# Placing the SBUF buffers of a long chain of float32 layers at fixed remainders

### Which function is being tuned?

```python
def first_block(x, mem, ...):
    f = swiglu(rms_norm(h, ffn1_pre_norm), ffn1_w_gate, ffn1_w_up, ffn1_w_down)
    h = h + 0.5 * rms_norm(f, ffn1_post_norm)
    mixed = hybrid_mixer(rms_norm(h, mix_pre_norm), w_in, ...)      # attention and gated delta rule
    h = h + rms_norm(mixed @ w_out, mix_post_norm)
    h = h + rms_norm(memory_cross_attention(...), mem_post_norm)
    f = swiglu(rms_norm(h, ffn2_pre_norm), ffn2_w_gate, ffn2_w_up, ffn2_w_down)
    return h + 0.5 * rms_norm(f, ffn2_post_norm)

def second_block(x, p, ...):
    for i in range(2):
        h = h + 0.5 * swiglu_2(rmsnorm(h, ffn1_norm[i]), ffn1_wg[i], ffn1_wu[i], ffn1_wd[i])
        h = h + hybrid_mixer_2(rmsnorm(h, mix_norm[i]), w_in[i], ...)   # short convolution and a scan
        h = h + 0.5 * swiglu_2(rmsnorm(h, ffn2_norm[i]), ffn2_wg[i], ffn2_wu[i], ffn2_wd[i])
        h = h + sigmoid(rmsnorm(h, ple_norm[i]) @ ple_w_gate[i]) * (p[i] @ ple_w_proj[i])
    return rmsnorm(h, final_norm)
```

### What was edited?

Every buffer starts at a multiple of 64 bytes of a partition. The buffers w_hi and w_lo start at a multiple of 512, and the hi and lo parts of every Split 256 bytes past a multiple of 512. A gap buffer that nothing uses fills the room in between. No instruction is added or removed.

```diff
+BANK, OPERAND_AT = 512, 256
...
 class Split:
     def __init__(self, k, name, tiles, stack=None, width=T):
-        self.hi = k.sb(name + "_hi", [P, tiles, width], F32R, stack)
-        self.lo = k.sb(name + "_lo", [P, tiles, width], F32R, stack)
+        self.hi = k.sb(name + "_hi", [P, tiles, width], F32R, stack, BANK, OPERAND_AT)
+        self.lo = k.sb(name + "_lo", [P, tiles, width], F32R, stack, BANK, OPERAND_AT)
...
-        self.w_hi = [self.sb(f"w_hi{i}", [P, CE], F32R) for i in range(SPLIT)]
-        self.w_lo = [self.sb(f"w_lo{i}", [P, CE], F32R) for i in range(SPLIT)]
+        self.w_hi = [self.sb(f"w_hi{i}", [P, CE], F32R, None, BANK) for i in range(SPLIT)]
+        self.w_lo = [self.sb(f"w_lo{i}", [P, CE], F32R, None, BANK) for i in range(SPLIT)]
...
-    def sb(self, name, shape, dtype=F32, stack=None):
-        return (stack or self.ctx).enter_context(self.nc.sbuf_tensor(name, shape, dtype))
+    def sb(self, name, shape, dtype=F32, stack=None, line=64, at=0):
+
+        stack = stack or self.ctx
+        start = -(-self.nc.sbuf_base // 32) * 32
+        if (at - start) % line:
+            stack.enter_context(self.nc.sbuf_tensor(name + "_gap", [P, (at - start) % line // 4], F32))
+        return stack.enter_context(self.nc.sbuf_tensor(name, shape, dtype))
```

### What does the profiler show before the change?

One profiled execution on the slowest core, in us unless ns is written; L12 is line 12 of the kernel. 1 busy time (PEld: TensorE's weight loads), 2 busy tenths in 40 slices (PEclk: granted clock), 3 DMA queues, 4 the chain that ended last, 5 costly groups with the idle time before them and its releaser, 6 DMA issues.

```text
span 2435.6 us, 42627 instructions
## 1 busy us (share of the span) xinstructions
PE 2278.2 (94%) x18610; PEld 2223.5 (91%) x18610; DVE 1600.2 (66%) x2250; ACT 1195.6 (49%) x1521; POOL 6.1 (0%) x12
## 2 busy tenths in 40 slices
PE   7998889888998999998998999999999989999997
PEld 7998789687998999998998999999999889899996
DVE  6655775465664665577777666576557787766655
ACT  5444533354544444555556544455454455654443
POOL 0000000000000000000000000000000000000000
PEclk9998899898999999999999999999999999999998
DMA  7653422243565465454344555555645543455652
GB/s 215 200 187 117 120 88 70 69 139 104 182 199 165 148 199 186 146 171 147 113 142 153 186 185 187 173 163 185 198 148 166 155 129 120 150 182 173 194 183 87
DMA packets 261673, 379.21 MB, mean 156 GB/s; under 512 B 11536, under 2 KB 146704, under 8 KB 261360
## 3 DMA queue, kind: packets, MB, share of 16 engines
q1 hardware_dynamic: 260880, 373.69, 48.4%
q0 software_dynamic: 608, 2.82, 0.3%
HBM read 375.42 MB, written 1.05 MB: 155 GB/s over the span
## 4 chain that ended last, share of the span: by engine, by line
PE 69%; DVE 20%; ACT 8%; issue 2%; DMA 1%; ACTq 0%; SPq 0%; DVEq 0%
PE acc L1026 62%; DVE w_lo L1432 7%; PE small L1026 6%; ACT w_hi L2139 2%; ACT squares L2160 1%; DVE m_x L1524 1%; DVE squares L1452 1%; DVE m_decay L2028 1%; DVE m_bc L1524 1%; ACT xn_hi L2152 1%; DVE m_conv_out L1524 1%; DVE m_conv_in L1876 0%; DMA w_raw<-w_in_dram 0%; DVE h L1485 0%; ACT m_x L2197 0%
## 5 line engine op out<-in xcount | busy, mean ns | idle before, releaser
L1432 DVE TENSOR_TENSOR w_lo<-w_raw,w_hi 128x1024 fp32r<-128x1024 f32 x708 | 852.7, 1223 | 527.2 <-ACT w_hi L2139 526.4
L1026 PE MATMUL acc<-xn_hi,w_hi 128*128 128x256 f32 x3648 | 1049.0, 288 | 52.6 <-DVE w_lo L1432 43.4
L1026 PE MATMUL acc<-xn_lo,w_hi 128*128 128x256 f32 x3648 | 1028.9, 282 | 0.0
L1026 PE MATMUL acc<-xn_hi,w_lo 128*128 128x256 f32 x3648 | 1027.8, 282 | 0.0
L2139 ACT CAST w_hi<-w_raw 128x1024 fp32r<-128x1024 f32 x708 | 724.1, 1046 | 469.0 <-PE acc L1026 451.2
L1026 PEld LDWEIGHTS acc<-xn_hi,w_hi 128*128 128x128 f32 x3648 | 703.0, 193 | 63.1 <-DVE w_lo L1432 47.7
L1026 PEld LDWEIGHTS acc<-xn_lo,w_hi 128*128 128x128 f32 x3648 | 705.4, 193 | 3.4 <-issue 2.7
L1026 PEld LDWEIGHTS acc<-xn_hi,w_lo 128*128 128x128 f32 x3648 | 701.8, 192 | 0.0
L1026 PE MATMUL acc<-g_hidden_hi,w_lo 128*128 128x256 f32 x704 | 199.3, 283 | 0.0
L1026 PE MATMUL acc<-g_hidden_hi,w_hi 128*128 128x256 f32 x704 | 199.3, 283 | 0.0
L1026 PE MATMUL acc<-g_hidden_lo,w_hi 128*128 128x256 f32 x704 | 199.3, 283 | 0.0
(11 more groups left out here) (368 smaller groups left out, 3037.2 us busy)
## 6 DMA issues: line engine op xcount, KB each, us to landing
w_raw<-w_in_dram SPq DMA_DIRECT2D x188, 512.0 KB, 3.8
w_raw<-ffn_wg_dram SPq DMA_DIRECT2D x88, 512.0 KB, 4.7
w_raw<-ffn_wu_dram SPq DMA_DIRECT2D x88, 512.0 KB, 4.0
w_raw<-ffn_wd_dram SPq DMA_DIRECT2D x88, 512.0 KB, 3.9
w_raw<-ffn_w_gate_dram SPq DMA_DIRECT2D x44, 512.0 KB, 4.8
w_raw<-ffn_w_up_dram SPq DMA_DIRECT2D x44, 512.0 KB, 4.5
w_raw<-ffn_w_down_dram SPq DMA_DIRECT2D x44, 512.0 KB, 3.8
w_raw<-m_w_out_dram SPq DMA_DIRECT2D x32, 512.0 KB, 4.3
```

Source lines behind the costliest of these rows:

```text
L1026: return e.matmul(out, lhs, rhs, start=start, stop=True, skip_group_check=True)
L1432: e.tensor_tensor(lo, k.raw_view(i), hi.bitcast(F32), SUB).then_inc(dve.inc("w_lo", i), 1)
```

### How long did it take before?

| | before |
|---|---|
| time, median of 3 runs | 2450.23 us (2430.07 to 2450.71) |
| profiled execution: its time, its span | 2437.99 us, 2435.6 us |
| mean granted TensorE clock | 0.969 |
| busy: PE, PEld | 2278.2 us (94%), 2223.5 us (91%) |
| busy: DVE, ACT | 1600.2 us (66%), 1195.6 us (49%) |
| DMA: bytes moved, mean rate | 379.21 MB, 156 GB/s |

### What was expected?

TensorE's big products were taken to bound the kernel, about 1510 us; a faster cadence offered 56 to 87 us, of which 40 us were taken off, giving 2410 us, range 2350 to 2455 us.

### Faster or slower?

Run time went up by 1.6%.

| | before | after |
|---|---|---|
| time, median of 4 runs each | 2447.56 us (2430.07 to 2450.71) | 2477.11 us (2473.72 to 2480.95) |
| ratio, after to before | | 1.0162, 95% interval 1.013 to 1.0194 |
| span of the profiled execution | 2435.6 us | 2478.5 us |
| mean granted TensorE clock | 0.969 | 0.969 |
| busy: PE, PEld | 2278.2 us, 2223.5 us | 2335.5 us, 2279.9 us |

The change made the kernel slower: by 1.6% by the ratio on record, by 1.2% by the quotient of the two medians above (1.0121), which lies just under the ratio's interval; all four executions after took longer than all four before. The program executes the same instructions (42,627 in both profiles), and VectorE and ScalarE take the time that they took before. TensorE alone is busy 57.3 us longer.

A forecast was written before the change was run, and what follows sets the result against it.

The forecast's parts named there:

- What bounds the kernel: Whole kernel: TensorE's big products bound it, acc matmuls being 62% of the chain, about 1510 us.
- TensorE's gain or loss does not arrive whole: Splits and vector work, 20% of the chain for DVE, stay as long; a faster TensorE meets those waits sooner.
- The step that failed: Long chains' 256-column products: from 117.8 to 113.4 ns wins 56 us of 1510; to 111 ns, 87 us.
- the fast chain with the m_merged products: Chain of 432 products, 48.98 us, 113.4 ns each; its operand starts 64 bytes further than the feed-forward hidden operands.
- The slowest chain: Feed-forward chain of 1524 matmuls, 182.83 us, 120.0 ns per product; the pace assumed if reads collide more often.
- The floor of 111 ns: Products of only 32 columns start 111 ns apart, taken to bound a step from below by the weight load.
- The doubt about quieter engines: The m_merged chain may owe part of its 113.4 ns pace to quieter engines beside it.
- The other side: Weight and operand reads collide more: 120.0 instead of 117.8 ns, 28 us more, 2478 us; slower by over 1%: 0.10.

### Why was the prediction wrong?

**The main cause.** The change puts every operand 256 bytes from the weights, and at that distance a product of 256 columns costs 120.0 ns. Before, most products had xn, the normalised input of a stage, as their operand; it started 64 bytes from the weights, and a product cost 113.3 or 117.8 ns. The mean step on xn went from 114.8 to 119.9 ns, 53 us over 10,408 steps, and the kernel took 2477.11 us in place of 2447.56 us. With the weights alone moved by 64 bytes, so that the distance is 192, the changed kernel took 2409.29 us, where the kernel before took 2434.56 us beside it (ratio on record 0.9869, interval 0.9834 to 0.9904); with the operands alone moved to 448 it took 2414.31 us. With the distance kept at 256 and the alignment of all buffers undone it took 2474.35 us.

**What bounds the kernel** was right. The prediction named TensorE's large products, and said that a part of their pace depends on where weights and operand start. That part exists: at a granted clock of 1.00, which is 2.4 GHz, the steps are 113.3, 117.8 or 120.0 ns, and nothing but addresses was changed between the kernels that show them. That TensorE's gain or loss does not arrive whole was right too: of 57.3 us, 42.9 us reached the span of the profiled executions, and the medians lie 29.55 us apart.

**The step that failed** is the one from 117.8 ns to 113.4 or 111 ns. The prediction took the fast chain with the m_merged products, 113.4 ns, as the pace that the new placement would give to all, and no row said that a distance of 256 bytes, which the change gives, belongs to the fast ones. The runs showed 120.0 ns there: a gain of 40 us was forecast, and the kernel took 29.55 us longer by the medians. The other end of that step, 117.8 ns, was wrong as well, because the prediction read the long chains only as a whole. The chain from 27 us, 115.6 ns in the mean, was two stages: xn at 113 ns, 64 bytes below the weights, and f_hidden (the hidden operand of the feed-forward stage) at 120 ns, at distance 0. The slowest chain, 120.0 ns in the mean, had xn at 117.8 ns and 22 steps of 213 ns at a granted clock of 0.50 in it. Split in that way, the trace of before showed that the 120.0 ns went with distance 0, and 113.3 or 117.8 ns with 64 to either side; it had nothing at 256. It supported no more than that the largest part of the products, xn, was already at or near the best pace seen, with 10,408 steps x 1.5 ns = 16 us between its mean of 114.8 and 113.3 ns, and that the hidden operands could win 3,166 steps x 6.7 ns = 21 us, both only if 256 were a good distance.

**The floor of 111 ns**, taken from products of 32 columns, played no part: those steps are 111 to 112 ns before and after, and no unbroken stage of products of 256 columns had a mean step below 113.3 ns.

**The doubt about quieter engines** beside the m_merged products was without ground: 113.3 ns was seen with xn in the feed-forward stages too, beside VectorE busy for 73.83 of 105 us and ScalarE for 52.67, and over the whole kernel the two work as long in all the kernels compared here (VectorE 1600 to 1601 us, ScalarE 1194 to 1196 us).

**The other side**, as the prediction told it, was that the new distance slows the products to 120.0 ns and the kernel takes 2478 us; measured were 2477.11 us. The pace came as told there, but the closeness of the time is luck. It was worked out as 28 us, from 117.8 to 120.0 ns; TensorE was in fact busy 57.3 us longer, part of that went into waits, and the executions of the kernel before alone spread over 20.64 us (2430.07 to 2450.71). This side was given a chance of 1 in 10, without a row that told what a distance of 256 does. What the runs show is that 256 bytes is no distance at all here: 0 and 256 gave the same 120.0 ns, 192 and 448 the same two paces of 113.3 and 117.8 ns, and 128 and 384 mostly 118.7 and 118.9 ns.

**The two places bear on each other.** Moving the weights alone by 64 bytes took the steps from 120.0 to 113.3 or 117.8 ns, with the operand where it was. The Trainium skill's page "SBUF — State Buffer" says under "Who interferes with whom" that TensorE has two independent read ports, one for the moving operand and one for the weight load, and that TensorE never waits on anyone. Two reads that are independent would leave the pace the same wherever the two start, so the runs do not agree with it (120.0 against 113.3 or 117.8 ns), and the measurement decides, though it does not show where in the chip the time goes. In cycles of 2.4 GHz the steps measured are 272, 283 and 288. The Trainium skill's page "TensorE: Matmul & The Clock Gate" gives 262 for an isolated step of 256 columns under "Back-to-back issue gap"; the shortest pace that a whole stage had here was 272.

**What stays open.** That the weight load and the moving operand get in each other's way in the memory fits every placement tried, but no run here looked into the memory itself, and a distance that is no multiple of 64 was not tried. At 64, 192 and 448 a chain runs at 113.3 or at 117.8 ns and keeps its pace up to its next wait; what chooses between them was not found.

### What carries over to other kernels?

Where TensorE loads weights while it streams an operand, as here with 128x128 weights and 256 columns of float32, look at the step from start to start by stage, and set it beside the remainders by 256 bytes of the two addresses: a distance of 64 or 192 was up to 5.6% faster for a product (113.3 against 120.0 ns) than 0 or 256 in this kernel. A placement that looks neat, all at multiples of 256 or 512, is the worst one seen here, and one constant changes it. And before a mean pace is taken as room to win, split it by operand: the largest group may already be at the best pace.

### What was not expected of the hardware?

The pace of a matmul is not a function of the distance alone: at one distance two paces were seen, 113.3 and 117.8 ns in the mean. With the weights at 64 and the operands at 256, three of the four executions took 2398.39 to 2411.79 us, and the profiled one 2433.74 us, with four of its six long chains at 117.8 ns or just over; at distance 256, where only one mean pace was seen, four executions lay within 2473.72 to 2480.95 us. That the choice of pace makes the spread is an inference from one profile, not shown by others.
